# A decoder trunk layer on eight cores: the first phase reordered, and one weight unit's lower part moved to GpSimd

## The chip, the cores and the metric

One program runs on all 8 cores of one Trainium2 chip. Each core has TensorE (PE), VectorE (DVE), ScalarE (ACT), GpSimd (POOL) and a queue of DMA issues (SP). The metric is the device time of the slowest core, in microseconds. Less is better.

## The reference, cut to what matters

One layer of a hybrid decoder trunk over 2048 tokens of width 1024: an adaLN-modulated norm, one input projection into a state-space mixer (group A) and a gated MLP over chunks (group B), an output projection, and a second sub-layer with a gated MLP. The change is in the beginning of the first sub-layer:

```python
c_act = jax.nn.silu(c)
mod = (c_act @ ada_w[l] + ada_b[l])[:, None, :]
sh1, sc1, g1, sh2, sc2, g2 = jnp.split(mod, N_MOD, axis=-1)
h = rmsnorm(x, norm1_g[l]) * (1 + sc1) + sh1
proj = h @ w_in
z, xbc, dt_raw, gm = jnp.split(proj, [...], axis=-1)
xbc = jax.nn.silu(causal_dwconv(xbc, conv_w, conv_b))
```

## The kernel before

**Tiles.** A core owns 256 tokens and recomputes the B and x parts of the projection for the seven tiles ahead of its own, because the state of the scan runs over all of them. The loop counter is `r`: tile 0 to tile 6 are such tiles, tile 7 is the core's own. A tile has ten projections `q` (two of B, eight of x), each of 128 output columns. Every fp32 product is made of three: activation and weight are split into an upper part (`h_hi`, `wx_hi`, made by ACT) and the rest (`h_lo`, `wx_lo`, made by DVE or POOL), so a projection is 8 rows of depth times 3 = 24 matmuls (L1542). Weights come in units of 1 MB; units 0 to 4 (`wx`) stay resident and serve B, x0/x1, x2/x3, x4/x5, x6/x7. Unit 4 serves projections 8 and 9 of each tile.

**First phase** (up to about 65 us). Shift and gain of the first norm need `c_act @ ada_w`, which comes in 8 chunks (`ada_raw`). For chunk `c`, DVE multiplies and adds four of the eight depth rows (`chunk_sum`, L1003 and L1006), PE takes the other four and the sum (`row_first`, L1631 and L1633), ACT copies the row (`mod_row_of`, L603), PE turns it into columns (`columns_first`, L1641), DVE adds bias and gain (`first_mods`, `first_gain`). With them depth row `k` of tile 0 becomes `h`: DVE scales x (`scale_first_x`, L1027), ACT adds the shift twice (`first_h`, L609 and L610), DVE takes the lower part (`low_first_h`, L1034), POOL masks the first columns (`mask_first_h`, L518), and PE multiplies it at once into the step sizes and the two B projections (`products_first`, L1660 and L1542).

**Norm of a later tile.** For tile `r`: ACT squares x (`squares_x`, L578), POOL adds the squares over depth (`reduce`, L477, four instructions), PE sums over partitions (`stat`, L1612), DVE takes the reciprocal root in nine steps (`x_rstd`, L893 to L864), POOL scales x (`norm_h`, L486), ACT makes upper part and full value (`high_h`, L588 and L590), POOL the lower part and the mask (`split_h`, L495 and L500). Only then may PE begin the tile (`h_ready`).

**Order.** Every engine runs its own list, written out by hand, and waits on semaphores. On POOL the order is mask of tile 0, reduce(1), norm_h(1), reduce(2), split_h(1). On DVE the nine steps of x_rstd(1) lie between the convolutions (L1071) of projections 3 to 5 of tile 0, and the lower parts of units 2, 3 and 4 (`low_w`, L1057, in quarters of 512 columns) behind those of projections 0 to 3, 5 and 6. The list `QUARTERED` names the units whose lower part DVE makes in quarters, and for which PE waits by quarters. `ON_GPSIMD` holds those that POOL makes whole (L509).

**Loads.** SP issues in order; a raw buffer has three places, so unit `n` waits until the lower part of unit `n-3` has been made.

Of the kernel before, what the change touches and what calls it, by code (L numbers as in the profile page):

```python
# [71 lines left out]
QUARTERED = (0, 1, 2, 3, 4)  # L72
# [44 lines left out]
MOD_TILE = 4  # L117
MOD_PARTS = {5: (0, 5), 6: (5, 10), 7: (10, 16)}
# [18 lines left out]
def build_program():  # L137
# [18 lines left out]
    with ctx:  # L156
# [244 lines left out]
        def _(sp):  # L401
# [52 lines left out]
        def _(pool):  # L454
# [15 lines left out]
            def reduce(r):  # L470
# [3 lines left out]
                for step, (to, half, count) in enumerate(SSUM_PARTS):  # L474
                    if step > 1:
# [36 lines left out]
            def mask_first_h():  # L512

                pool.wait_ge(const_in, 16 * 3)
                for k in range(KD):
                    pool.wait_ge(h0_lo, k + 1)
                    for t in (h_hi[0], h_lo[0]):
                        G.tensor_scalar(t[:, k, 0:HALO], t[:, k, 0:HALO].bitcast(F32), mask[:, 1:2], None, ALU.mult  # L518
                                        ).then_inc(h0_g, 1)
                pool.wait_ge(h0_g, 2 * KD)  # L520
                pool.sem_inc(h_ready, 2)

            mask_first_h()
            reduce(1)
            for r in range(1, R + 1):
# [5 lines left out]
                if r == 1:  # L531
                    split_h(r)
# [9 lines left out]
        def _(act):  # L542
# [62 lines left out]
            def first_h(k):  # L605

                act.wait_ge(xs0_ok, k + 1)
                x = x_raw[0][:, k, 0:PW]
                A.activation(h_hi[0][:, k, 0:PW], x, ACT.Identity, bias=mod(M_SH1, k)).then_inc(hhi_ok, 1)  # L609
                A.activation(x, x, ACT.Identity, bias=mod(M_SH1, k)).then_inc(h0_full, 1)  # L610
# [75 lines left out]
            squares_x(1)  # L686

            for q in range(NCONV):
# [10 lines left out]
                if r < R:  # L699
# [11 lines left out]
                    if r == 0 and 5 <= i < 8:  # L711
                        high_h(1, ((0, 1, 2), (3, 4, 5), (6, 7))[i - 5])
# [127 lines left out]
        def _(dve):  # L840
# [89 lines left out]
            def dt_rest(r, n):  # L930
# [26 lines left out]
                else:  # L957
                    V.tensor_tensor(da[:, 0:nch, :], t, rows[:, 1:2, :].broadcast_to([P, nch, NH]), ALU.mult
# [9 lines left out]
            def beside(r, i, gap):  # L968
# [19 lines left out]
            def dt_weights():  # L988

                dve.wait_ge(a_exp, 1)  # L990
                V.tensor_scalar(rows[:, 1, :], rows[:, 1, :], -1.0, None, ALU.mult).then_inc(a_ok, 1)
                dve.wait_ge(a_ok, 1)
                dve.wait_ge(wdt_h, 1)
                V.tensor_tensor(wdt_parts[:, :, 1, :], wdt_raw[:], wdt_parts[:, :, 0, :].bitcast(F32), ALU.subtract
                                ).then_inc(wdt_l, 1)

# [25 lines left out]
            def scale_first_x(k):  # L1022

                x = x_raw[0][:, k, 0:PW]
# [1004 lines left out]
```

## Time and profile before

| what | us |
|---|---|
| timed runs | 761.0, 762.19, 764.15; median 762.19 |
| profiled execution | 759.39 |
| its span on the slowest core (core 1) | 758.0 |
| spans of the eight cores | 755.8 to 758.0 |
| busy: PE, DVE, ACT, POOL | 716.3 (94%), 548.5 (72%), 395.6 (52%), 219.0 (29%) |

The profile gives the busy time of every engine, the granted clock of PE in tenths, the chain of work that ended last, and every instruction with its start, its duration and what ended the idle time before it. PE's records overlap, since matmuls are pipelined: the distance between two starts is the cost of one. One matmul of fp32 shows as two records where neither operand is split.

### The profile page before, as it was taken

To read this page: it belongs to the slowest core of one execution; us is meant where nothing else is said; L and a number is where in the kernel's file an instruction comes from. 1 tells how busy PE (TensorE), PEld (TensorE's weight loads), DVE (VectorE), ACT (ScalarE), POOL (GpSimd) and SP (SyncE) were. 2 spreads that over 40 slices of the span, in tenths; PEclk is the share of its full clock that TensorE was granted. 3 is DMA by queue.
4 is the path that set the end of the run, shared out by engine and by line. 5 is a ranking of instruction groups with operands and counts; after the bars stand their busy time and mean duration, and the time that the engine had idled before them with its cause. 6 is when DMAs were issued, how large, how long until landed. Compare 5 with 4: busy or idle time off the path is not lost.

```text
span 758.0 us, 16149 instructions; the slowest of 8 cores (755.8 to 758.0 us)
## 1 busy us (share of the span) xinstructions
PE 716.3 (94%) x5401; PEld 662.5 (87%) x5401; DVE 548.5 (72%) x1119; ACT 395.6 (52%) x620; POOL 219.0 (29%) x217
## 2 busy tenths in 40 slices
PE   2898789999999999999999999999999999999994
PEld 0457779989999989999989889999999999999993
DVE  2566977889887589887657865789889876755443
ACT  2227739384848466655463643455547555445430
POOL 0023446253535345415143666760000000000000
PEclk9898889999999999999999999999999999999997
DMA  8963131604040323124131137244644655435611
GB/s 232 336 222 118 52 109 60 224 2 168 1 169 1 126 100 112 57 73 152 57 112 46 67 127 211 109 167 168 228 163 148 221 194 194 156 121 187 190 40 57
DMA packets 22656, 99.98 MB, mean 132 GB/s; under 512 B 1968, under 2 KB 10416, under 8 KB 13232
## 3 DMA queue, kind: packets, MB, share of 16 engines
q1 hardware_dynamic: 22576, 98.95, 38.9%
q8 instruction: 46, 0.75, 0.4%
q14 instruction: 34, 0.28, 0.1%
HBM read 97.89 MB, written 1.06 MB: 131 GB/s over the span
## 4 chain that ended last, share of the span: by engine, by line
PE 77%; DVE 11%; issue 6%; ACT 3%; DMA 1%; POOL 1%; DVEq 1%; SPq 0%; ACTq 0%; POOLq 0%
PE banks L1542 56%; PE bank L1542 3%; DVE acc L1071 3%; PE banks L1703 2%; DVE adasum L1049 2%; PE banks L1631 2%; PE banks L1679 2%; PE bank L1593 2%; DMA ada_raw<-ada_first 1%; PE banks L1760 1%; PE banks L1737 1%; PE bank L1619 1%; PE banks L1633 1%; ACT x_raw L590 1%; PE banks L1746 1%
## 5 line engine op out<-in xcount | busy, mean ns | idle before, releaser
L1542 PE MATMUL banks<-h_hi,wx_hi 128*128 128x260 f32 (+1 forms) x640 | 195.0, 305 | 4.4 <-DVE wx_lo L1057 2.9
L1542 PE MATMUL banks<-h_hi,wx_lo 128*128 128x260 f32 (+1 forms) x640 | 184.2, 288 | 0.0
L1542 PE MATMUL banks<-h_lo,wx_hi 128*128 128x260 f32 (+1 forms) x640 | 184.0, 287 | 0.0
L1071 DVE SCALAR_TENSOR_TENSOR acc<-banks,vecs_sb,acc 128x256 f32<-128x256 f32 (+1 forms) x246 | 117.6, 478 | 51.2 <-ACT acc L625 40.1
L1542 PE MATMUL banks<-h_hi,w_hi 128*128 128x258 f32 (+1 forms) x512 | 149.1, 291 | 0.0
L1542 PE MATMUL banks<-h_hi,w_lo 128*128 128x258 f32 (+1 forms) x512 | 144.8, 283 | 0.0
L1542 PE MATMUL banks<-h_lo,w_hi 128*128 128x258 f32 (+1 forms) x512 | 144.7, 283 | 0.0
L1542 PEld LDWEIGHTS banks<-h_hi,wx_hi 128*128 128x128 f32 x640 | 123.3, 193 | 8.8 <-issue 8.2
L1542 PEld LDWEIGHTS banks<-h_lo,wx_hi 128*128 128x128 f32 x640 | 123.9, 194 | 2.3 <-issue 2.2
L1542 PEld LDWEIGHTS banks<-h_hi,wx_lo 128*128 128x128 f32 x640 | 123.5, 193 | 0.0
L561 ACT ACTIVATE w_hi<-raw 128x2048 fp32r<-128x2048 f32 (+1 forms) x59 | 103.8, 1762 | 31.8 <-PE banks L1542 16.1
L509 POOL TENSOR_TENSOR w_lo<-raw,w_hi 128x512 fp32r<-128x512 f32 x60 | 89.1, 1516 | 86.2 <-ACT w_hi L561 86.2
L1057 DVE TENSOR_TENSOR w_lo<-raw,w_hi 128x2048 fp32r<-128x2048 f32 (+1 forms) x44 | 89.7, 2044 | 16.9 <-ACT w_hi L561 16.7
L1542 PEld LDWEIGHTS banks<-h_hi,w_hi 128*128 128x128 f32 x512 | 96.7, 189 | 2.6 <-issue 2.3
L1542 PEld LDWEIGHTS banks<-h_lo,w_hi 128*128 128x128 f32 x512 | 97.0, 189 | 1.5 <-issue 1.4
L1542 PEld LDWEIGHTS banks<-h_hi,w_lo 128*128 128x128 f32 x512 | 96.8, 189 | 0.0
L625 ACT ACTIVATE acc<-banks,vecs_sb 128x256 f32<-128x256 f32 (+1 forms) x82 | 45.6, 557 | 76.1 <-PE banks L1542 75.9
L539 POOL TENSOR_TENSOR x<-x,rst 128x258 f32<-128x258 f32 x2 | 1.5, 776 | 247.0 <-DVE x L1532 247.0
L486 POOL TENSOR_TENSOR x_raw<-x_raw,rst 128x520 f32<-128x520 f32 (+1 forms) x28 | 33.0, 1211 | 90.6 <-DVE rst L864 90.6
L495 POOL TENSOR_TENSOR h_lo<-x_raw,h_hi 128x260 fp32r<-128x260 f32 (+1 forms) x56 | 44.1, 791 | 39.9 <-ACT x_raw L590 39.4
L477 POOL TENSOR_TENSOR x_sq<-x_sq 128x520 f32<-128x520 f32 (+3 forms) x28 | 38.1, 1369 | 16.1 <-ACT x_sq L578 14.1
L636 ACT ACTIVATE xT<-acc 128x256 f32<-128x256 f32 (+1 forms) x78 | 32.3, 414 | 14.6 <-DVE acc L1071 13.9
(314 smaller groups left out, 1473.3 us busy)
## 6 DMA issues: line engine op xcount, KB each, us to landing
raw<-units SPq DMA_DIRECT2D x64, 1024.0 KB, 5.0
raw<-units SPq DMA_DIRECT2D x16, 704.0 KB, 4.2
ada_raw<-ada_first SPq DMA_DIRECT2D x8, 1024.0 KB, 18.8
x_raw<-x_pre SPq DMA_DIRECT2D x7, 1040.0 KB, 8.7
x_raw<-x_own SPq DMA_DIRECT2D x1, 1048.0 KB, 5.8
x<-x_own SPq DMA_DIRECT2D x1, 1032.0 KB, 11.0
out<-x SPq DMA_DIRECT2D x4, 258.0 KB, 2.6
wsT<-ws_t SPq DMA_DIRECT2D x1, 512.0 KB, 4.5
```

The costliest lines, as they stand in the source:

```text
L477: G.tensor_tensor(x_sq[:, to:to + count, 0:w], x_sq[:, to:to + count, 0:w], x_sq[:, to + half:to + half + count, 0:w], ALU.add).then_inc(s ...
L486: G.tensor_tensor(x, x, rst[:, 0:w].unsqueeze(1).broadcast_to([P, KD // XN_PARTS, w]), ALU.mult).then_inc(xn_ok, 1)
L495: G.tensor_tensor(lo[:, k, 0:w], x_raw[r % 2][:, k, 0:w], hi[:, k, 0:w].bitcast(F32), ALU.subtract).then_inc(hlo_ok, 1)
L509: ins = G.tensor_tensor(lo[:, part], raw[:, n % RAW, part], hi[:, part].bitcast(F32), ALU.subtract)
L561: A.activation(hi[:, 0:size], raw[:, n % RAW, 0:size], ACT.Copy).then_inc(w_hi_ok, 1)
L625: A.activation(acc[:, q % 4, 0:t], bank[q % 3][:, HALO:HALO + t], ACT.Identity, bias=vec("cb", j), scale=vec("cw", 36 + j)).then_inc(tap_o ...
L636: A.activation(dst, acc[:, q % 4, 0:t], ACT.Silu).then_inc(silu_ok, 1)
L1049: V.scalar_tensor_tensor(out=part, in0=new_rows, scalar=c_act[:, k:k + 1], in1=part, op0=ALU.mult, op1=ALU.add).then_inc(ada_ok, 1)
L1057: ins = V.tensor_tensor(lo[:, c], raw[:, n % RAW, c], hi[:, c].bitcast(F32), ALU.subtract)
L1071: ins = V.scalar_tensor_tensor(out=a[:, 0:t], in0=bank[q % 3][:, lo:lo + t], scalar=vec("cw", 12 * (2 - back) + j), in1=a[:, 0:t], op0=ALU ...
L1542: ins = T.matmul(out, w, a, start=first and n == 0, stop=last and n == 2)
L1593: ins = T.matmul(bank[7][:, 0:w], wdt[:, 2 * NH * k:2 * NH * k + P], a[r % 2][:, k, 0:w], start=k == 0 and a is h_hi, stop=k == KD - 1 and ...
```

## The change

Four things are done.

1. PE begins with five matmuls of `ones` on 512 columns, with two more in chunk 0 and three in chunk 1 (`WARM`). Their result is overwritten.
2. The first phase is put in another order. SP loads chunk 0, x of tile 0 and chunk 1 ahead of weight unit 0, and x of tile 1 behind chunk 5 instead of behind unit 1. The root of tile 0's norm is finished before chunk 2. x is scaled by the root alone, four depth rows at a time; the gain goes into ACT's two instructions. The products of depth row k follow chunk k+3 instead of k+2. Unit 0's lower parts lie among the chunks.
3. Tile 1's squares (ACT), their sum (POOL), its `stat` (PE) and its root (DVE) move into the first phase. ACT makes two depth rows of `high_h(1)` beside each of projections 4 to 7, instead of three, three and two beside 5 to 7.
4. Unit 4 leaves `QUARTERED`: POOL makes its lower part, behind reduce(2) and ahead of split_h(1). PE waits for the whole of it ahead of projection 8.

```diff
-QUARTERED = (0, 1, 2, 3, 4)
+QUARTERED = (0, 1, 2, 3)
+WARM = (5, 2, 3)
+X1_BEHIND, SQUARES_AT = 5, 5
...
-            load(0)
             first_chunk(0)
             sp.dma_start(x_raw[0][:, :, 0:PW], x_pre_d[0]).then_inc(x_in[0], 16)
+            first_chunk(1)
+            load(0)
...
-            for c in range(1, N_ADA):
+            for c in range(2, N_ADA):
                 first_chunk(c)
+                if c == X1_BEHIND:
+                    sp.dma_start(x_raw[1][:, :, 0:PW], x_pre_d[1]).then_inc(x_in[1], 16)
             load(1)
-            sp.dma_start(x_raw[1][:, :, 0:PW], x_pre_d[1]).then_inc(x_in[1], 16)
...
                 if r == 1:
+                    low_w(4)
                     split_h(r)
...
-            for c in range(1, N_ADA):
+            for c in range(3, N_ADA):
                 mod_row_of(c)
                 first_h(c - 1)
+                if c == SQUARES_AT:
+                    squares_x(1)
...
-                    if r == 0 and 5 <= i < 8:
-                        high_h(1, ((0, 1, 2), (3, 4, 5), (6, 7))[i - 5])
+                    if r == 0 and 4 <= i < 8:
+                        high_h(1, (2 * i - 8, 2 * i - 7))
...
-                if r == 0 and 10 <= at < 15:
-                    for n in range(2 * (at - 10), min(2 * (at - 9), RSTD_STEPS)):
-                        x_rstd(1, n)
...
-                x = x_raw[0][:, k, 0:PW]
+                x = x_raw[0][:, 4 * half:4 * half + 4, 0:PW]
                 dve.wait_ge(rst_ok, 1)
-                V.scalar_tensor_tensor(out=x, in0=x, scalar=mod(M_SC1, k), in1=rst[:, 0:PW], op0=ALU.mult, op1=ALU.mult
+                V.tensor_tensor(x, x, rst[:, 0:PW].unsqueeze(1).broadcast_to([P, 4, PW]), ALU.mult).then_inc(xs0_ok, 1)
...
-                if q in (0, 1, 2, 3, 5, 6):
+                if q in (0, 1, 2, 3):
...
-                    if q in (2, 4, 6, 8):
+                    if q in (2, 4, 6):
...
+            def warm(count):
+                for _ in range(count):
+                    T.matmul(bank[0][:, 0:512], ones[:], ones[:, 0:1].broadcast_to([P, 512]), start=True, stop=True)
+            pe.wait_ge(const_ok, 3)
+            warm(WARM[0])
             pe.wait_ge(const_ok, 9)
             for c in range(N_ADA):
                 row_first(c)
-                if c >= 2:
-                    products_first(c - 2)
+                if c >= 3:
+                    products_first(c - 3)
+                elif c == 0:
+                    warm(WARM[1])
                 columns_first(c)
                 if c == 0:
                     stat_first()
+                if c == 1:
+                    warm(WARM[2])
+            products_first(KD - 3)
+            stat(1)
             products_first(KD - 2)
             products_first(KD - 1)
...
-                if q == 3:
-                    stat(1)
```

The order of the lists shows three places. First TensorE at its start, before the change; `adasum` holds the sums of DVE, `x_sq` the squares of tile 0:

```order
L1631 MATMUL banks<-ada_raw,c_act 1x256 x4
L1633 MATMUL banks<-adasum,ones 1x256
L1641 MATMUL banks<-ones,mod_row 128x1 x2
L1650 MATMUL banks<-x_sq,ones 128x260 x8
L1631 MATMUL banks<-ada_raw,c_act 1x256 x4
```

and after it:

```order
L1836 MATMUL banks<-ones 128x512 x5
L1660 MATMUL banks<-ada_raw,c_act 1x256 x4
L1662 MATMUL banks<-adasum,ones 1x256
L1836 MATMUL banks<-ones 128x512 x2
L1670 MATMUL banks<-ones,mod_row 128x1 x2
L1679 MATMUL banks<-x_sq,ones 128x260 x8
```

Matmuls on `ones` now stand ahead of the first chunk and ahead of its columns.

Second, VectorE at the end of the first phase, before the change; `wx_lo_109` is the lower part of unit 1, `acc` the first convolution:

```order
L1027 SCALAR_TENSOR_TENSOR x_raw_93<-x_raw_93,mods,rst 128x260
L1057 TENSOR_TENSOR wx_lo_109<-raw,wx_hi_104 128x512 x2
L1034 TENSOR_TENSOR h_lo_91<-x_raw_93,h_hi_89 128x260
L1057 TENSOR_TENSOR wx_lo_109<-raw,wx_hi_104 128x512 x2
L1071 SCALAR_TENSOR_TENSOR acc<-banks,vecs_sb,acc 128x256 x3
```

and after it:

```order
L1049 TENSOR_TENSOR h_lo_91<-x_raw_93,h_hi_89 128x260
L874 TENSOR_TENSOR rt<-rt,ms 128x260
L1072 TENSOR_TENSOR wx_lo_109<-raw,wx_hi_104 128x512
L876 SCALAR_TENSOR_TENSOR rt<-rt 128x260
L878 SCALAR_TENSOR_TENSOR rst<-rt,rst 128x260
L1072 TENSOR_TENSOR wx_lo_109<-raw,wx_hi_104 128x512
L872 TENSOR_TENSOR rt<-rst 128x260
L1072 TENSOR_TENSOR wx_lo_109<-raw,wx_hi_104 128x512
L880 SCALAR_TENSOR_TENSOR rt<-rt,ms 128x260
L1072 TENSOR_TENSOR wx_lo_109<-raw,wx_hi_104 128x512
L881 SCALAR_TENSOR_TENSOR rst<-rt,rst 128x260
L1086 SCALAR_TENSOR_TENSOR acc<-banks,vecs_sb,acc 128x256 x3
```

The steps of tile 1's root (`rt`, `rst`) lie between the quarters of unit 1, ahead of the first convolution; its first three steps stand just ahead of this piece.

Third, GpSimd behind the last mask of tile 0, before the change; `x_raw_94` and `h_lo_92` belong to tile 1, the second pair of rows on `x_sq` to tile 2:

```order
L477 TENSOR_TENSOR x_sq<-x_sq 128x260
L486 TENSOR_TENSOR x_raw_94<-x_raw_94,rst 128x2x260 x4
L477 TENSOR_TENSOR x_sq<-x_sq 128x2x260 x3
L477 TENSOR_TENSOR x_sq<-x_sq 128x260
L495 TENSOR_TENSOR h_lo_92<-x_raw_94,h_hi_90 128x260 x8
```

and after it:

```order
L522 TENSOR_SCALAR h_lo_91<-h_lo_91,mask 128x4
L492 TENSOR_TENSOR x_raw_94<-x_raw_94,rst 128x2x260 x4
L483 TENSOR_TENSOR x_sq<-x_sq 128x2x260 x3
L483 TENSOR_TENSOR x_sq<-x_sq 128x260
L515 TENSOR_TENSOR wx_lo_112<-raw,wx_hi_107 128x512 x4
L501 TENSOR_TENSOR h_lo_92<-x_raw_94,h_hi_90 128x260 x8
```

Four instructions for unit 4 (`wx_lo_112`) stand between tile 2's sums and tile 1's lower parts.

## Rows read from the trace of the kernel before

**Rows 1.** Busy by window: from:to length, engines' busy (instructions), PEclk, DMA share, GB/s.

```profile
60.00:105.00 45.00, 36.88 (x236) 34.32 (x236) 37.12 (x85) 31.44 (x49) 23.20 (x24) 0.81 0.21 72
105.00:133.00 28.00, 28.00 (x212) 25.82 (x211) 20.11 (x58) 19.73 (x36) 11.52 (x14) 1.00 0.33 115
```

**Rows 2.** The chain in order of time: start, length, engine, tile, line, records.

```profile
30.89 3.50 PE banks L1631 x8
...
37.27 1.82 PE banks L1631 x8
...
53.84 1.82 PE banks L1631 x8
...
62.97 1.31 PE banks L1542 x6
...
115.00 2.91 PE banks L1542 x24
```

**Rows 3.** Busy by window, columns as in rows 1.

```profile
30.00:33.00 3.00, 3.00 (x10) 1.48 (x11) 1.89 (x5) 0.91 (x2) 0.10 (x1) 0.50 0.96 306
...
39.00:42.00 3.00, 3.00 (x19) 2.00 (x19) 1.46 (x6) 1.18 (x3) 0.34 (x1) 1.00 0.94 307
...
93.80:100.40 6.60, 4.78 (x23) 4.50 (x22) 5.34 (x10) 5.68 (x13) 6.32 (x8) 0.50 0.00 0
```

**Rows 4.** SP's issues: start, length, line; chunk 2, then x of tile 1.

```profile
11.48 0.55 SPq L415 DMA_DIRECT2D ada_raw<-ada_first  x1
...
18.49 0.69 SPq L427 DMA_DIRECT2D x_raw<-x_pre  x1
```

**Rows 5.** Issue to landing (last number, us): chunk 2, x of tile 1, x of tile 2.

```profile
ada_raw<-ada_first SPq DMA_DIRECT2D x1, 1024.0 KB, 14.8
...
x_raw<-x_pre SPq DMA_DIRECT2D x1, 1040.0 KB, 31.1
...
x_raw<-x_pre SPq DMA_DIRECT2D x1, 1040.0 KB, 8.7
```

**Rows 6.** The four-term sums of the chunks: ns min/median/max, first and last start.

```profile
L1006 DVE SCALAR_TENSOR_TENSOR adasum<-ada_raw,c_act,adasum x24: 475/481/494, 14.0 to 55.1; 128x256 f32<-128x256 f32 x24
```

**Rows 7.** VectorE in order of time: start, busy, line, tiles [idle before <- releaser].

```profile
59.59 1.28 DVE L1057 TENSOR_TENSOR wx_lo<-raw,wx_hi 128x512 fp32r<-128x512 f32 x2
...
65.82 1.66 DVE L1071 SCALAR_TENSOR_TENSOR acc<-banks,vecs_sb,acc 128x256 f32<-128x256 f32 x3 [2.76 <-ACT acc L625]
...
68.09 2.40 DVE L1057 TENSOR_TENSOR wx_lo<-raw,wx_hi 128x512 fp32r<-128x512 f32 x2
...
85.70 0.42 DVE L864 SCALAR_TENSOR_TENSOR rst<-rt,rst 128x260 f32<-128x260 f32 x1
```

**Rows 8.** GpSimd in order of time, columns as in rows 7.

```profile
86.26 4.68 POOL L486 TENSOR_TENSOR x_raw<-x_raw,rst 128x520 f32<-128x520 f32 x4 [15.26 <-DVE rst L864]
90.91 5.94 POOL L477 TENSOR_TENSOR x_sq<-x_sq 128x520 f32<-128x520 f32 x4
96.81 6.12 POOL L495 TENSOR_TENSOR h_lo<-x_raw,h_hi 128x260 fp32r<-128x260 f32 x8
103.10 0.62 POOL L500 TENSOR_SCALAR h_hi<-h_hi,mask 128x32 fp32r<-128x32 f32 x1 [0.17 <-POOL h_lo L495]
```

**Rows 9.** GpSimd's lower parts of weights in the whole span, columns as in rows 6.

```profile
L509 POOL TENSOR_TENSOR w_lo<-raw,w_hi x60: 1263/1302/3382, 343.0 to 503.6; 128x512 fp32r<-128x512 f32 x60
```

**Rows 10.** ScalarE in order of time: squares of tile 2, last part of tile 1.

```profile
76.70 1.93 ACT L578 ACTIVATE x_sq<-x_raw 128x2080 f32<-128x2080 f32 x1
...
98.06 0.60 ACT L590 ACTIVATE x_raw<-x_raw,mods 128x260 f32<-128x260 f32 x1
```

**Rows 11.** TensorE in order of time: projection 8 of tile 0, start of tile 1.

```profile
96.49 0.56 PE L1542 MATMUL banks<-h_hi,wx_hi 128*128 128x260 f32 x1 [1.82 <-DVE wx_lo L1057]
...
103.19 0.60 PE L1612 MATMUL bank<-x_sq,ones 128*128 128x260 f32 x2
104.41 0.36 PE L1542 MATMUL banks<-h_hi,wx_hi 128*128 128x260 f32 x1 [0.62 <-POOL h_lo L500]
```

More of the change, by code:

```diff
@@ L474, in reduce @@
                 for step, (to, half, count) in enumerate(SSUM_PARTS):
+                    if r == 1 and step == 2:
+                        mask_first_h(5)
                     if step > 1:
@@ L510, in low_w, with mask_first_h @@
                 ins.then_inc(w_lo_ok[0], 1)
[L512 to L523, printed above, removed]
+            def mask_first_h(k):
+                pool.wait_ge(h0_lo, k + 1)
+                for t in (h_hi[0], h_lo[0]):
+                    G.tensor_scalar(t[:, k, 0:HALO], t[:, k, 0:HALO].bitcast(F32), mask[:, 1:2], None, ALU.mult
+                                    ).then_inc(h0_g, 1)
+            pool.wait_ge(const_in, 16 * 3)
+            for k in range(5):
+                mask_first_h(k)
             reduce(1)
+            for k in range(6, KD):
+                mask_first_h(k)
+            pool.wait_ge(h0_g, 2 * KD)
+            pool.sem_inc(h_ready, 2)
             for r in range(1, R + 1):
@@ L995, in dt_weights, with negative_rates @@
                                 ).then_inc(wdt_l, 1)
+            def negative_rates():
+                dve.wait_ge(a_exp, 1)
+                V.tensor_scalar(rows[:, 1, :], rows[:, 1, :], -1.0, None, ALU.mult).then_inc(a_ok, 1)
             def chunk_sum(c, k):
@@ L1290, in _ @@
             for k in range(ADA0_SUMMED):
-                low_w(0, k)
                 chunk_sum(0, k)
-            for n in range(3):
+            first_mods(0)
+            first_gain(0)
+            for k in range(ADA0_SUMMED):
+                chunk_sum(1, k)
+            for n in range(4):
                 x_rstd(0, n)
-            chunk_sum(1, 0)
-            x_rstd(0, 3)
-            chunk_sum(1, 1)
-            first_mods(0)
+            first_mods(1)
             x_rstd(0, 4)
-            chunk_sum(1, 2)
-            first_gain(0)
-            x_rstd(0, 5)
-            chunk_sum(1, 3)
-            x_rstd(0, 6)
+            first_gain(1)
+            for n in range(5, RSTD_STEPS):
+                x_rstd(0, n)
+            for k in range(ADA0_SUMMED):
+                chunk_sum(2, k)
+            scale_first_x(0)
+            low_w(0, 0)
             dt_weights()
-            x_rstd(0, 7)
-            x_rstd(0, 8)
-            scale_first_x(0)
-            for c in range(2, N_ADA):
+            low_first_h(0)
+            for c in range(3, N_ADA):
                 chunk_sum(c, 0)
-                low_first_h(c - 2)
                 chunk_sum(c, 1)
@@ L1315, in _ @@
                 first_gain(c - 1)
-                chunk_sum(c, 3)
-                scale_first_x(c - 1)
+                for k in range(3, ADA0_SUMMED):
+                    chunk_sum(c, k)
+                low_first_h(c - 2)
+                if c == 4:
+                    scale_first_x(1)
+                if c < 6:
+                    low_w(0, c - 2)
+                if c == 6:
+                    negative_rates()
             low_first_h(KD - 2)
@@ L1322, in _ @@
             dve.sem_inc(mod_ok, 1)
-            scale_first_x(KD - 1)
+            x_rstd(1, 0)
+            x_rstd(1, 1)
+            x_rstd(1, 2)
+            low_first_h(KD - 1)
+            x_rstd(1, 3)
             low_w(1, 0)
+            x_rstd(1, 4)
+            x_rstd(1, 5)
             low_w(1, 1)
-            low_first_h(KD - 1)
+            x_rstd(1, 6)
             low_w(1, 2)
+            x_rstd(1, 7)
             low_w(1, 3)
+            x_rstd(1, 8)
             ada_next = 0
@@ L1339, in _ @@
                     token_major(q - 3)
-                if q in (0, 1, 2, 3, 5, 6):
-                    m, quarter = {0: (2, 0), 1: (2, 2), 2: (3, 0), 3: (3, 2), 5: (4, 0), 6: (4, 2)}[q]
+                if q in (0, 1, 2, 3):
+                    m, quarter = {0: (2, 0), 1: (2, 2), 2: (3, 0), 3: (3, 2)}[q]
                     low_w(m, quarter)
```

26 lines of the change are left out of this document (14 added, 12 removed).

## The prediction

> **What bounds the kernel now.** I read the busy time by window first. From 105 us on TensorE is busy without a break: 28.00 of 28.00 us at a granted clock of 1.00 in the window behind the start of tile 1, while every other engine has slack. Ahead of that, from 60 to 105 us, it is busy 36.88 of 45.00 us at a mean clock of 0.81 [rows 1]. What the change does lies wholly ahead of 105 us, so its worth is one number: how much earlier TensorE can begin tile 1, which it does at 104.41 [rows 11]. Behind that point the same instructions follow at the same pace, so the end moves by the same amount.
>
> Then I went back along the chain. At 104.41 TensorE waits for GpSimd's mask of tile 1 [rows 11]. GpSimd runs from 86.26 to there without a break: scaling 4.68, sum of squares of tile 2 5.94, lower parts 6.12, masks [rows 8]. It had been idle for 15.26 us before, until VectorE finished the root of tile 1 at 85.70 + 0.42 [rows 7, 8]. TensorE itself was hardly earlier: projections 8 and 9 end with the statistics at 103.19 + 0.60, since projection 8 stood still until 96.49 for VectorE's lower part of unit 4 [rows 11] and ran with the clock at 0.50, the level of 1.2 GHz [rows 3]. So two chains end within 0.5 us of each other, and both must be shortened. The change does that: it takes the root out of the stretch and the lower part off VectorE.
>
> The first phase is a chain on TensorE too. From chunk 3 to chunk 7 a chunk's step costs (53.84 - 37.27) / 4 = 4.14 us, with the clock at 1.00; chunk 2's step costs 37.27 - 30.89 = 6.38, with the clock at 0.50 for most of it [rows 2, 3].
>
> **The first phase.** Chunk 2 was issued at 11.48 and landed 14.8 later, at 26.3 [rows 4, 5], but TensorE took it at 30.89. In the new order the same megabytes stand ahead of it in the queue, so I keep 26.3; now the root of tile 0 is done before, and chunk 2 waits for nothing else. VectorE's four terms cost 4 x 0.48 [rows 6] and three hand-overs of some 0.1, 2.2 us, beside TensorE's own 1.82 [rows 2]. What is left of a step, 4.14 - 1.82 = 2.3, loses the eight products (24 matmuls in 2.91 [rows 2], so 1.0) and gains some 0.5 of hand-overs: chunk 3 starts at 26.3 + 2.2 + 1.8 = 30.3. In chunk 3 VectorE has to do four rows of x (two instructions of 512 cost 1.28 [rows 7], so 1.3), a quarter of unit 0 (0.64) and one lower part ahead of the sums, which makes this step 1.3 longer than TensorE's own: 5.4. Chunk 4 starts at 35.7, chunk 7 three steps later at 48.1, against 53.84: 5.7 us earlier, and its columns are done at 52.3.
>
> The ten matmuls on `ones` lie ahead of landings, where TensorE is idle. I cost them at nothing, as long as they end before 26.3; a warm one is bounded below by 0 and above by 2 x 0.875, the cost of an L1631 matmul at the low level (3.50 / 4) at twice the columns [rows 2], so the three behind chunk 1 take at most 5.3 us. x of tile 1 goes ahead of chunks 6 and 7 and costs them a place. It used to land at 18.49 + 31.1 = 49.6, last but two [rows 4, 5]; now unit 1 takes that place, and ScalarE needs it at about 52. Three us of cover; what comes later than that counts fully.
>
> **From there to the first convolution.** It began at 65.82 [rows 7]. Now GpSimd sums the squares of tile 1 as soon as ScalarE has them: chunk 5 starts at 35.7 + 4.1 = 39.8, its row is there some 2.5 later, one depth row takes about 1.0 and the squares 1.93 [rows 10], so 45.3, and with the mask of that depth row on GpSimd some 46.5. The sums take 5.94 [rows 8], another mask lies between them, and the statistics come at 53.6 to 54.2 on TensorE (an estimate to half a us). Then VectorE does nine steps of about 0.42 [rows 7], one lower part, four quarters of unit 1 at 0.64 and some hand-overs: 3.7 + 0.4 + 2.6 + 0.3 = 7.0. First convolution at 61.3, 4.5 us earlier. The root, which ended at 86.12, is then done too, and GpSimd scales tile 1 (4.68 [rows 8]) from 61.3 to 66.0, where it was idle.
>
> **Tile 0.** From the first convolution to the squares of tile 2, ScalarE and VectorE have the same list as before: 76.70 - 65.82 = 10.9 us [rows 7, 10]. GpSimd read beside the first pair of unit 2 before (2.40 instead of 1.28 for two quarters [rows 7]) and does so now. The squares end at 61.3 + 10.9 + 1.93 = 74.1. Their x comes 8.7 us after its issue [rows 5], which follows unit 1's last quarter at about 61: 70, in time.
>
> The Trainium skill, "SBUF — State Buffer", section "Who interferes with whom", speaks against giving GpSimd more to read here: a VectorE instruction with both inputs in SBUF and a GpSimd instruction that reads SBUF exclude each other for a whole instruction. The pair at 68.09 agrees with it. By that page one more pair of quarters beside GpSimd's sums would cost another 1.1 us; by the list it is unit 3's second pair, which the path below does not go through.
>
> GpSimd then goes on from 74.1: 0.1 hand-over, sums 5.94, lower part of unit 4, lower parts of tile 1 6.12, then 0.17 and 104.41 - 103.10 = 1.31 to TensorE's start [rows 8, 11]. Before this, GpSimd made no lower part of a weight in this stretch; elsewhere one of 512 columns takes 1.263 to 3.382, median 1.302 [rows 9]. Four are 5.1 at least and 13.5 at most. VectorE has few instructions with two SBUF inputs at that moment, so I take 6.0, close to the median. GpSimd's chain gives a start at 74.1 + 0.1 + 5.94 + 6.0 + 6.12 + 0.17 + 1.31 = **93.7**.
>
> TensorE's own chain: projections 8 and 9 wait for unit 4's lower part, whole, at 86.2. Before, it came by quarters; that cover is gone. Each has 24 matmuls: 2.91 at full clock, 24 x 1.31 / 6 = 5.2 at half [rows 2]. TensorE has stood still just before, as it had before 96.49, when the clock was at 0.50 [rows 3, 11]. I take one projection at half and one at full clock: 86.2 + 5.2 + 2.9 and 1.0 for transposes and statistics give **95.3**, which is later than 93.7 and sets the start. ScalarE made its last part of tile 1 at 98.66 [rows 10]; it is 4.5 us earlier by the shift and waits less for VectorE, which has lost the root and unit 4; below 92 it is not on the path.
>
> **The sum.** 104.4 - 95.3 = 9.1 us. The profiled execution would take 759.4 - 9.1 = 750.3. The median of the runs, 762.2, lies 2.8 above the profiled execution; from it the sum gives 753.1. I predict **753 us**.
>
> **Rivals.**
>
> *GpSimd sets the start, with TensorE warm.* The projections run at 2.9 each, TensorE is ready at 93.0, GpSimd at 93.7: 10.7 us, **751.5**. For it: the wait is shorter than before. Against it: the clock was low in the same place.
>
> *Both projections at half clock.* 86.2 + 10.4 + 2.0 = 98.6: 5.8 us, **756.4**. For it: 93.8 to 100.4 was all low [rows 3]. A GpSimd part near its upper bound gives as much: each us that unit 4 takes beyond 6.0 goes to the end.
>
> *ScalarE doesn't get earlier.* Its list in tile 0 is as long as before, and the root's absence may give it nothing, if its waits only move. With the last part at 98.66 GpSimd needs 0.8 + 0.17 + 1.31 more: 100.9, so 3.5 us, **758.7**. That would be no measurable change.
>
> *Slower: the first phase runs at the low level.* Its new order starves TensorE in chunks 1 to 3, and if the clock stays low through the steps that follow, each costs up to 6.4 instead of 4.14, and more with VectorE's terms behind it. Five such steps are 11.2 us: the start of tile 1 at 106.5, **764.3**. It decides a little beyond four low steps (9.1 / 2.24 = 4.1). Against it: steps 3 to 7 had the same instructions and ran at 1.00 [rows 3], and the matmuls on `ones` are there for it.
>
> **How the numbers follow.** The forecast (752 to 755.5) gets 0.60, GpSimd setting the start 0.15, both at half clock 0.14, ScalarE no earlier 0.06, slower 0.05. The likeliest gives 753. For the range I take the first three and what the bounds of unit 4's part and of the landings add, 749.5 to 758; it leaves out 0.11 and a little. A measurement of this kernel tells about 0.5% from no change, 3.8 us. Faster by more than that are the first three, less their tails: 0.88; within it 0.08; slower 0.04.
>
> **What would show it.** Right: TensorE takes chunk 2 as it lands near 26 and steps on by 4.1 from chunk 4; the first convolution near 61; GpSimd's scaling of tile 1 right behind it; unit 4's lower part between about 80 and 86 in four instructions of 1.3 to 1.5; tile 1 near 95; from there the same 654 us as before. Wrong: clock at 0.50 in the steps of chunks 3 to 7; chunk 2 or unit 1 landing late; GpSimd waiting for ScalarE's squares beyond 75; or an idle TensorE in tile 1, which would mean that the gain is given back behind the start.

## The result and the profile after

The changed kernel takes **756.3 us** in the median of four runs (755.5 to 757.0), the kernel before 761.8 beside it. The ratio is 0.9923, with a 95% interval from 0.9902 to 0.9944: 5.9 us in 762 (the medians themselves lie 5.5 apart). The prediction was 753 us, a gain of 9.1. The sign and the range of 749.5 to 758 hold; the narrower band of its main forecast, 752 to 755.5, does not. The start of tile 1 moved about as far as the prediction said, and nearly half of that was gone at the end.

The profiled execution of the changed kernel took 756.1 us, its span is 754.6, and its slowest core is core 3. TensorE in order of time on that core (start, length, line, records): the first pieces of chunks 2, 3 and 4, the statistics that end tile 0, the start of tile 1. They answer to [rows 2, 11].

```profile
27.03 1.89 PE L1660 MATMUL banks<-ada_raw,c_act 128*1 128x256 f32 x8 [2.15 <-DMA ada_raw<-ada_first]
...
30.93 1.89 PE L1660 MATMUL banks<-ada_raw,c_act 128*1 128x256 f32 x8
...
36.25 1.02 PE L1660 MATMUL banks<-ada_raw,c_act 128*1 128x256 f32 x4
...
93.46 0.60 PE L1641 MATMUL bank<-x_sq,ones 128*128 128x260 f32 x2
95.15 0.36 PE L1571 MATMUL banks<-h_hi,wx_hi 128*128 128x260 f32 x1 [1.09 <-POOL h_lo L506]
```

Chunk 2 now waits for its DMA alone (2.15 us of idle time), no longer for the root. Tile 1 starts at 95.15 on this core; it was 104.41 on the slowest core before.

VectorE on core 3, in order of time: the first convolution, the first pair of quarters of unit 2, and two short steps in tile 1.

```profile
60.76 1.67 DVE L1086 SCALAR_TENSOR_TENSOR acc<-banks,vecs_sb,acc 128x256 f32<-128x256 f32 x3
...
63.33 3.36 DVE L1072 TENSOR_TENSOR wx_lo<-raw,wx_hi 128x512 fp32r<-128x512 f32 x2
...
107.03 1.25 DVE L956 TENSOR_SCALAR dt_b<-dt_b 128x32 f32<-128x32 f32 x1
108.20 1.25 DVE L957 TENSOR_SCALAR dt_s<-dt_e 128x32 f32<-128x32 f32 x1
```

GpSimd on core 3, answering to [rows 8]: scaling of tile 1, sums of tile 2, unit 4, the last lower part of tile 1 with its masks, and the scaling of tile 2.

```profile
60.99 5.15 POOL L492 TENSOR_TENSOR x_raw<-x_raw,rst 128x520 f32<-128x520 f32 x4 [3.35 <-DVE rst L881]
74.91 5.04 POOL L483 TENSOR_TENSOR x_sq<-x_sq 128x520 f32<-128x520 f32 x4 [8.77 <-ACT x_sq L587]
79.92 5.51 POOL L515 TENSOR_TENSOR wx_lo<-raw,wx_hi 128x512 fp32r<-128x512 f32 x4
...
93.17 0.74 POOL L501 TENSOR_TENSOR h_lo<-x_raw,h_hi 128x260 fp32r<-128x260 f32 x1 [0.25 <-ACT x_raw L599]
94.08 0.37 POOL L506 TENSOR_SCALAR h_hi<-h_hi,mask 128x32 fp32r<-128x32 f32 x1 [0.17 <-POOL h_lo L501]
94.42 0.37 POOL L506 TENSOR_SCALAR h_lo<-h_lo,mask 128x32 fp32r<-128x32 f32 x1
104.69 4.72 POOL L492 TENSOR_TENSOR x_raw<-x_raw,rst 128x520 f32<-128x520 f32 x4 [9.90 <-DVE rst L881]
```

Its last lower part waits for ScalarE (L599 is the line of ScalarE's last step on a depth row of x), where before GpSimd itself was late.

The windows of [rows 1] on core 3 (columns as there), and TensorE's waits from 95 to 345 us (us in total, times, longest):

```profile
60.00:105.00 45.00, 36.52 (x278) 33.75 (x277) 38.11 (x87) 28.53 (x46) 22.18 (x23) 1.00 0.37 124
105.00:133.00 28.00, 27.06 (x213) 25.64 (x212) 21.86 (x50) 21.76 (x39) 16.78 (x18) 1.00 0.30 103
```

```profile
PE banks L1708 <- DVE xdec L1114: 2.6, 4, 0.8
PE bank L1622 <- DVE ms L910: 1.2, 3, 0.5
PE banks L1571 <- POOL h_lo L506: 1.1, 1, 1.1
PE bank L1726 <- DVE later_da L984: 0.9, 3, 0.4
```

Before, TensorE was busy 28.00 of 28.00 us from 105 on; now it has gaps there, and VectorE ends them (the row on GpSimd's `h_lo` is the wait at the very start of tile 1). Such gaps stood before too, behind that window of 28 us: from tile 1 to tile 7 TensorE on core 3 waited 2.1 us for VectorE before the change and 4.7 after. `xdec`, the longest of these waits, is x of a tile turned into rows of tokens and weighted; the weights need the step sizes dt. To see how much the gaps are worth I took from the trace of every core the moment at which each tile's dt product starts (the first matmul of L1593 before, L1622 after), some 3 us into the tile. The differences are the lengths of the tiles, and the rest goes to TensorE's last instruction. Means over the eight cores, in us:

| | start in tile 1 | tile 1 | tile 2 | tile 3 | tile 4 | tile 5 | tile 6 | from there to the end |
|---|---|---|---|---|---|---|---|---|
| before | 105.0 | 38.4 | 39.3 | 38.2 | 41.7 | 39.8 | 38.3 | 404.5 |
| after | 96.7 | 39.8 | 39.3 | 38.8 | 41.7 | 39.9 | 39.0 | 405.3 |

So the start is 8.3 us earlier, and 3.9 are lost behind it in stretches whose instructions the change hardly touches: 1.4 in tile 1, 0.6 in tile 3, 0.8 in tile 6, 0.8 behind tile 7 and 0.3 in the others (from unrounded means). Tile 1 took 38.4 on every core before; tile 3 took 38.2 on every core before and 38.8 on every core after. That is no scatter: something in the tile runs differently. Some other means mix lengths that differ by core: tile 2 takes from 38.8 to 39.9 before and from 38.9 to 40.4 after, tile 6 either 37.8 to 37.9 or 38.9 to 39.0 before.

One remark for the numbers below: on the chip of the four runs that keep GpSimd still or hold it back, and in some executions of the run without the scaling, part of the cores had a lower granted clock and the times are longer; there the tiles are read from cores whose clock was 1.00 in them.

### The profile page after: what moved, and what is told of

Same layout as the page of the kernel before. It is cut to its first block, busy times and chain, and to the rows that moved or that the text cites. A ratio compares the mean times of both kernels' runs of the same rounds, so it can differ in the third digit from the quotient of the medians.

```text
span 754.6 us, 16176 instructions; the slowest of 8 cores (749.8 to 754.6 us)
## 1 busy us (share of the span) xinstructions
PE 716.0 (95%) x5421; PEld 658.7 (87%) x5421; DVE 555.4 (74%) x1109; ACT 398.6 (53%) x620; POOL 223.4 (30%) x221
## 3 DMA queue, kind: packets, MB, share of 16 engines
q1 hardware_dynamic: 22576, 98.95, 39.2%
HBM read 97.89 MB, written 1.06 MB: 131 GB/s over the span
## 4 chain that ended last, share of the span: by engine, by line
PE 66%; DVE 16%; issue 9%; ACT 4%; DMA 3%; DVEq 1%; SPq 1%; ACTq 0%
PE banks L1571 50%; DVE acc L1086 4%; PE bank L1571 3%; DVE adasum L1064 3%; DMA ada_raw<-ada_first 3%; PE banks L1732 2%; PE bank L1622 2%; PE banks L1708 1%; PE banks L1789 1%; PE banks L1766 1%; DVE wx_lo L1072 1%; PE bank L1648 1%; DVE dt_p L967 1%; DVE y_lo L1288 1%; ACT h_hi L597 1%
## 5 line engine op out<-in xcount | busy, mean ns | idle before, releaser
L1571 PE MATMUL banks<-h_hi,wx_hi 128*128 128x260 f32 (+1 forms) x640 | 192.2, 300 | 4.4 <-DVE acc L1086 3.0
L1571 PE MATMUL banks<-h_hi,wx_lo 128*128 128x260 f32 (+1 forms) x640 | 181.6, 284 | 0.0
L1571 PE MATMUL banks<-h_lo,wx_hi 128*128 128x260 f32 (+1 forms) x640 | 181.6, 284 | 0.0
L1571 PEld LDWEIGHTS banks<-h_hi,wx_hi 128*128 128x128 f32 x640 | 120.8, 189 | 8.3 <-issue 7.5
L1571 PEld LDWEIGHTS banks<-h_lo,wx_hi 128*128 128x128 f32 x640 | 121.2, 189 | 2.3 <-issue 2.2
L1571 PEld LDWEIGHTS banks<-h_hi,wx_lo 128*128 128x128 f32 x640 | 120.9, 189 | 0.0
L1072 DVE TENSOR_TENSOR w_lo<-raw,w_hi 128x2048 fp32r<-128x2048 f32 (+1 forms) x44 | 89.8, 2046 | 18.2 <-ACT w_hi L570 18.0
L1571 PEld LDWEIGHTS banks<-h_hi,w_hi 128*128 128x128 f32 x512 | 96.7, 189 | 2.6 <-issue 2.3
L483 POOL TENSOR_TENSOR x_sq<-x_sq 128x520 f32<-128x520 f32 (+3 forms) x28 | 36.9, 1329 | 21.3 <-ACT x_sq L587 19.4
L646 ACT ACTIVATE xT<-acc 128x256 f32<-128x256 f32 (+1 forms) x78 | 32.5, 416 | 19.4 <-DVE acc L1086 18.8
```

What stands on the lines that cost most here:

```text
L646: A.activation(dst, acc[:, q % 4, 0:t], ACT.Silu).then_inc(silu_ok, 1)
L1072: ins = V.tensor_tensor(lo[:, c], raw[:, n % RAW, c], hi[:, c].bitcast(F32), ALU.subtract)
L1571: ins = T.matmul(out, w, a, start=first and n == 0, stop=last and n == 2)
```

## The experiments

**Theory A:** VectorE's chain of short steps on dt (18 steps of 128x32 that mostly need each other; three stand some 5 us behind the marker of the tile, the other 15 begin 8.6 to 9.8 us behind it) is blocked by GpSimd instructions that read SBUF at the same time. How much it loses depends on how the two fall against each other; the change has moved them. **Rivals:** VectorE enters tile 1 late and TensorE waits for that; or the loss belongs to one edit, such as unit 4.

**No matmuls on `ones`.**

```
-WARM = (5, 2, 3)
+WARM = (0, 0, 0)
```

> The changed kernel without its ten matmuls on ones. Theory (the gain comes from the order of the first phase, the matmuls only keep the clock up): in the changed kernel chunks 2 to 7 are bounded by landings and by VectorE at steps of 3.94 us, so at most chunks 0 to 2 run at the lower level, each step from chunk 3 on stays at 3.9 to 4.2, start of tile 1 at 95 to 96.5, time 756 to 757.5. Rival (without them the clock stays at 0.50 for several steps): a low step was 6.38 us against 4.14 before, five of them put the start of tile 1 at 106 and the time at 764 to 767.

758.8 us, ratio 0.9971 (0.9954 to 0.9989). The start marker, the first matmul of the dt product in tile 1, is at 97.9 in the mean, 1.2 later than in the changed kernel, and TensorE ends 2.0 later. Core 1 from 27 to 52 us, first without the matmuls and then with them (columns as in rows 1):

```profile
27.00:52.00 25.00, 23.54 (x106) 11.96 (x107) 18.20 (x47) 11.14 (x20) 7.81 (x12) 0.80 0.96 333
```

```profile
27.00:52.00 25.00, 22.44 (x125) 12.92 (x124) 19.74 (x48) 13.61 (x24) 10.84 (x17) 1.00 0.95 321
```

Without them the clock is at its lower level for part of chunks 2 and 3, and on cores 0 to 2 chunk 4 begins at 36.8 to 39.4 instead of 33.3 to 34.7; behind it the step is 3.94 again. The landings of the chunks scatter by core: on core 3 chunk 4 even begins earlier, at 34.0 instead of 36.3, and in the mean of the eight it is 1.6 later. So the rival with five low steps falls, and the theory, which had them worth no more than 1 us or so, was low: by the traces they are worth some 2. The ratios alone say 3.7, with an interval of about 1.6 to 5.7.

**Unit 4 back on VectorE** (otherwise the changed kernel).

```
-QUARTERED = (0, 1, 2, 3)
+QUARTERED = (0, 1, 2, 3, 4)
...
-                    low_w(4)
...
-                if q in (0, 1, 2, 3):
+                if q in (0, 1, 2, 3, 5, 6):
...
-                    if q in (2, 4, 6):
+                    if q in (2, 4, 6, 8):
```

> The changed kernel with the lower part of the fifth weight unit back on VectorE. Theory (the unit on GpSimd is worth something because VectorE's tile 0 is full): VectorE has two pairs of quarters more, 2.4 us each, in front of projection 8, which waits for them; GpSimd is done 5.5 us sooner but then waits for ScalarE; start of tile 1 97 to 99 instead of 95.2, time 758 to 760. Rival (ScalarE's last part of tile 1, at 93.0 in the changed kernel, sets the start whoever makes unit 4): start at 95 to 96, time 756 to 757.

755.9 us, ratio 0.9937 (0.9917 to 0.9957): not to be told from the changed kernel. The start marker is at 97.2, 0.5 later; the tiles are a little shorter (39.0 instead of 39.8 in tile 1, 38.4 instead of 38.8 in tile 3, 38.1 instead of 39.0 in tile 6), the stretch behind them longer (405.3 to 408.3). The time is the rival's, but its cause is not: on every core ScalarE and GpSimd are done before TensorE begins tile 1, and TensorE begins it without a wait; on seven of the eight it had stood 1.5 us for VectorE's unit 4 in projection 8. With the root gone from tile 0, VectorE has nearly enough room for unit 4.

**Unit 4 alone** (the kernel before with that edit only: the reverse of the diff above, `low_w(4)` behind the sums of tile 2).

> The kernel before with only the fifth unit's lower part moved to GpSimd (first phase, root of tile 1 and x of tile 1 as before). Theory (the parts need each other): GpSimd is free for it only at 86.3 + 4.7 + 5.9 = 96.9, has it at 102.4 and the lower parts of tile 1 at 108.5; TensorE's projections 8 and 9 end at about 109; the start of tile 1 is at 110 instead of 104.4, the time 5 to 6 us above the kernel before, ratio 1.007. Rival (each edit gives its own share): VectorE is freed of 4.8 us, ratio 0.995 to 0.998.

767.1 us, ratio 1.0090 (1.0068 to 1.0113); the marker of tile 1 is at 110.4 against 105.0. The edit needs the early root; alone it costs about what was worked out.

**Delay** (three idle matmuls ahead of tile 1).

```
+                if q == PER:
+                    for _ in range(3):
+                        T.matmul(bank[q % 3][:, 0:512], ones[:], ones[:, 0:1].broadcast_to([P, 512]), start=True, stop=True)
```

> The changed kernel with three idle matmuls of 512 columns on TensorE at the start of tile 1 (2.7 us of delay; the result is the same). Theory A (the gain of 9.2 us at the start of tile 1 is partly given back because VectorE enters the tile some 1.8 us late and TensorE then waits for it): VectorE catches up during the delay, and the end moves by less than 1.5 us, to 756 to 757.8. Theory B (the give-back has nothing to do with VectorE's lateness at the start): the end moves by the whole 2.7, to 758.5 to 759.5.

759.6 us, ratio 0.9973 (0.9954 to 0.9991), too wide for 1.5 against 2.7. (Theory A of this expectation is VectorE's late entry, the first rival above.) The ratios put it 3.8 above the changed kernel, with an interval of about 1.7 to 5.9; the profiled execution is the fastest of its runs, and by its trace the marker is 2.0 later and the end 1.4; tile 1 takes 39.2. By the end alone, late entry would pass. VectorE does enter tile 1 late in the changed kernel: against the marker (core 0, with core 3 before), its first convolution step in the tile is 1.4 us later than before. But its first dt step (L941) is at +5.29 against +5.12: it has caught up by then. The 1.25 us steps come after that. And with the delay VectorE enters as before (first convolution step at +0.98 in both), yet tile 1 takes 39.2 and not 38.4. So the lateness is at most a part of the 1.4 us; by theory A the 0.6 that the delay gives back comes from another phase of the two engines.

**GpSimd kept still in tiles 1 to 5**, in both kernels. Left out of the computation are the scaling of x and the lower parts of h for tiles 2 to 6.

```
             def norm_h(r):
+                if 1 < r < R:
+                    pool.sem_inc(xn_ok, XN_PARTS)
+                    return
             def split_h(r):
+                if 1 < r < R:
+                    pool.wait_ge(hhi_ok, KD * (r + 1))
+                    pool.wait_ge(hfull_ok, KD * r)
+                    pool.sem_inc(hlo_ok, KD)
+                    pool.sem_inc(h_ready, 2)
+                    return
```

> The kernel before, with GpSimd's scaling and lower parts of h for tiles 2 to 6 left out (it only passes the signals on), so that in tiles 1 to 5 GpSimd reads no SBUF beside VectorE's short steps on dt; its sums of squares stay. Theory A (those reads block VectorE's steps, and by chance more so in the changed kernel, which is where its gain is given back): each of tiles 1 to 5 loses up to 1 to 2 us, time 755 to 759. It is to be set against the same cut in the changed kernel. Theory B (the give-back has another cause): tiles stay at 38.4, 38.9 to 39.9, 38.2, 41.7, 39.7.

> The changed kernel with the same cut. Theory A: tiles 1 to 5 take the same time as in the cut kernel before, to 0.2 us each, so the 8 to 9 us by which tile 1 starts earlier are still there at tile 6, and the time is 7 to 8.5 us below that of the cut kernel before. Theory B: tile 1 still takes 1.5 and tile 3 still 0.6 longer than in the cut kernel before, and the difference of the times stays at about 5.5.

The kernel before took 783.2 beside them. Ratios 0.9964 (0.9936 to 0.9993) and 0.9867 (0.9824 to 0.9910): one kernel is now 8.5 us below the other by the medians (781.3 and 772.8), with a wide interval. The tiles on cores 0 to 3 say it sharply: before 38.2, 38.4, 38.0, 41.5, 38.3, after 38.4, 38.4, 38.0, 41.5, 38.4, the same on four cores to 0.1. Tiles 1 to 5 together, which differed by 2.4 us (197.3 and 199.7), now differ by 0.3 (194.4 and 194.7). One step of the dt chain in tiles 1 to 5, grouped (ns least/median/greatest, first and last start): the kernel before, the changed kernel, and the changed kernel with GpSimd still.

```profile
L946 DVE TENSOR_TENSOR dt_q<-dt_s x5: 1057/1060/1067, 116.2 to 274.4; 128x32 f32<-128x32 f32 x5
```

```profile
L957 DVE TENSOR_SCALAR dt_s<-dt_e x5: 169/170/1249, 108.2 to 269.2; 128x32 f32<-128x32 f32 x5
L963 DVE TENSOR_TENSOR dt_q<-dt_s x5: 604/1056/1066, 110.4 to 270.6; 128x32 f32<-128x32 f32 x5
L967 DVE SCALAR_TENSOR_TENSOR dt_p<-dt_p,dt_q x30: 173/194/805, 111.8 to 275.5; 128x32 f32<-128x32 f32 x30
```

```profile
L966 DVE TENSOR_SCALAR dt_s<-dt_e x5: 175/175/178, 109.5 to 266.7; 128x32 f32<-128x32 f32 x5
L972 DVE TENSOR_TENSOR dt_q<-dt_s x5: 192/193/193, 110.6 to 267.8; 128x32 f32<-128x32 f32 x5
L976 DVE SCALAR_TENSOR_TENSOR dt_p<-dt_p,dt_q x30: 180/188/194, 111.4 to 272.4; 128x32 f32<-128x32 f32 x30
```

The square of s (`dt_q`) costs 0.19 us by itself and 1.06 beside GpSimd. The edit also makes GpSimd an earlier feeder of TensorE, but that is no rival here: in the whole kernels TensorE waited for GpSimd in none of tiles 2 to 7, on any core. Theory A is shown for tiles 1 to 5. The runs also show that the kernel before lost to the same thing, some 3 us, and the changed kernel 5.

The whole kernels say the same without leaving anything out: the later the dt chain ends, the longer the tile. Tile 1 takes 38.4 on all cores of the kernel before, where the chain ends 17.0 us behind the marker. In the changed kernel and in the runs with unit 4 back or with the delay it takes 39.0 to 39.2 wherever the chain ends at 17.6 to 17.7, and 39.9 to 40.0 wherever it ends at 18.2 to 18.4.

**Only the scaling left out** (the first half of that edit, changed kernel).

> The changed kernel with only GpSimd's scaling of tiles 2 to 6 left out; its lower parts of h and sums of squares stay. It tells the two reads apart. If the scaling does all the blocking: tiles 1 to 5 take 38.4, 38.4, 38.0, 41.5, 38.4 as in the kernel where both were left out, time 751 to 753. If the lower parts do it too: tile 1 loses the 1.5 us of the two first steps of the dt chain that stand beside the scaling, the others keep part of their excess (39 to 39.5 for tiles 2 and 5, 38.4 for tile 3), time 753 to 755. If neither: 756.

Two of its executions, 755.2 and 754.8, can be set beside the changed kernel; that gives no interval. Tiles 1 to 5 take 39.0, 38.9, 38.1, 41.8, 40.1 on every core. The same steps (L966, L970 are those of L963, L967 above):

```profile
L966 DVE TENSOR_TENSOR dt_q<-dt_s x5: 192/192/194, 108.9 to 267.7; 128x32 f32<-128x32 f32 x5
L970 DVE SCALAR_TENSOR_TENSOR dt_p<-dt_p,dt_q x30: 179/193/689, 109.7 to 272.7; 128x32 f32<-128x32 f32 x30
```

The first steps are free, the later ones still reach 0.69: the scaling blocks the chain's beginning, the lower parts of h its middle. Both do it, as the middle one of the three outcomes has it, though tile 1 lost 0.9 instead of 1.5 and tile 5 nothing.

**Holding GpSimd back** until the dt chain is done, whole kernels, changed and before.

```
             def norm_h(r):
+                if r > 1:
+                    pool.wait_ge(da_ok, r)
...
                 norm_h(r)
-                if r > 1:
-                    split_h(r)
                 if r < R:
                     reduce(r + 1)
                 if r == 1:
                     low_w(4)
-                    split_h(r)
+                split_h(r)
...
-                    if i == 5 and 0 < r < R - 1:
+                    if i == 3 and 0 < r < R - 1:
...
-                    elif r and 1 <= i < 5:
+                    elif r and 5 <= i < 9:
```

> The changed kernel, whole, with GpSimd's preparation of the next tile (tiles 2 to 7) held back until VectorE's dt chain of the running tile is done, some 18 us into the tile; sums of squares ahead of the lower parts, ScalarE's parts at the convolutions 5 to 8. Theory A: the dt chain runs unblocked, tile 1 takes 38 instead of 39.9, tile 2 38 instead of 39 to 40, time 751 to 754. Theory B: tiles as in the changed kernel, 756. It ends above 758 if GpSimd, which then works without a break from 18 to some 36 us into a tile of 39, comes late for the next tile.

> The kernel before with the same hold. Theory A: its tiles were blocked less by chance (38.4 where the changed kernel has 39.9), so it gains less, 0 to 3 us: 758 to 762, and the changed kernel with the hold is 7 to 9 us faster than it. Theory B: it stands to the changed kernel with the hold as before, 5.5 us above.

Slower: 794.9 and 803.0 beside 783.2, ratios 1.0152 (1.0109 to 1.0195) and 1.0267 (1.0232 to 1.0302). The dt chain ran free (`dt_q` at 192 to 194 ns in tiles 1 to 5 on core 1), but TensorE waited for GpSimd's masks at the start of six tiles; core 1, changed kernel, 95 to 355 us:

```profile
PE banks L1571 <- POOL h_lo L508: 18.7, 6, 3.8
```

The hold cost more than it saved: both forecasts of a gain missed. The two kernels stand 8.1 us apart, the distance that theory A named, but this does not bear on it. In both of them TensorE waits for GpSimd at six tile starts, 18.1 to 19.4 us in all on every core, so GpSimd and not the dt chain sets the length of the tiles.

**The root earlier**, so that the scaling is done ahead of the dt chain; **one late unit held** on GpSimd until VectorE's root of the group norms is done; and both.

```
-                    if i == 5 and 0 < r < R - 1:
+                    if i == 4 and 0 < r < R - 1:
...
-                    if i == 9 and r < R - 1:
+                    if i == 8 and r < R - 1:
...
-                if r < R - 1 and at >= 28:
+                if r < R - 1 and at >= 25:
```

```
             def low_w(m):
+                if m == N_RES + S_U + 3:
+                    pool.wait_ge(g_ok, 1)
```

> The changed kernel, whole, with the root of each next tile some 3 to 6 us earlier (squares right behind ScalarE's last part at the fourth convolution, statistics behind the ninth projection instead of the tenth), so that GpSimd's scaling of the next tile ends at about +4 to +8 us of a tile, ahead of VectorE's dt chain, which begins at +8.6. Theory A (the chain's short steps are blocked by GpSimd's reads): tile 1 takes 38.4 to 39 instead of 39.9, the other tiles lose 0 to 1 us each, time 752 to 755. Theory B (the tiles' excess does not come from the scaling; the lower parts do it alone): tiles as in the changed kernel, 756. If the earlier root takes VectorE's time from the convolutions that end a tile, TensorE waits there and it is slower, 758 or more.

> The changed kernel, whole, with GpSimd's lower part of one late weight unit (the last one ahead of the output projection) held back until VectorE has its first gated column behind the root of the group norms. In the changed kernel two steps of this root took 1.86 and 2.98 us beside that unit, 0.76 before. Theory A: they take 0.76 again, the stretch behind tile 7 is 1 us shorter, 404.1 instead of 405.0, time 755 to 755.5, which is within what the measurement tells; the trace decides. Theory B (the steps are long for another reason): 405.0, no change. If TensorE then waits for the held unit, 405.5 to 407.

> Both of these edits together. Theory A: the gains add, 751 to 754, 8 to 10 us below the kernel before, which is what the start of tile 1 had promised. Theory B: 756 as the changed kernel.

With the early root 767.4, ratio 1.0076 (1.0057 to 1.0095): tiles 2, 3 and 5 take 41.7, 41.2, 43.5. TensorE on core 0 waits for VectorE's token rows:

```profile
PE banks L1705 <- DVE xdec L1111: 10.0, 10, 1.6
```

The scaling did get out of the way: the dt chain's 18 steps take 4.7 to 4.9 us in all, where they took 5.8 to 7.2 in the changed kernel. But the chain begins later in a tile. The root now stands among the convolutions that end a tile, and GpSimd's sums fell beside other short steps: `wgt` and `later_da` (the weights of the token rows and a sum for the later tiles) took 1.09 and 1.32 us in tile 2. The collisions were moved, not removed.

With the held unit 755.6, ratio 0.9927 (0.9911 to 0.9942), as the changed kernel. The two last steps of the root, in the kernel before (core 3), in the changed kernel (core 3) and with the hold (core 0):

```profile
483.19 0.76 DVE L863 SCALAR_TENSOR_TENSOR rt<-rt,ms 128x258 f32<-128x258 f32 x2
483.86 0.76 DVE L864 SCALAR_TENSOR_TENSOR rst<-rt,rst 128x258 f32<-128x258 f32 x2
```

```profile
479.19 1.86 DVE L880 SCALAR_TENSOR_TENSOR rt<-rt,ms 128x258 f32<-128x258 f32 x2
480.98 2.98 DVE L881 SCALAR_TENSOR_TENSOR rst<-rt,rst 128x258 f32<-128x258 f32 x2
```

```profile
477.38 0.96 DVE L882 SCALAR_TENSOR_TENSOR rt<-rt,ms 128x258 f32<-128x258 f32 x2
478.26 0.76 DVE L883 SCALAR_TENSOR_TENSOR rst<-rt,rst 128x258 f32<-128x258 f32 x2
```

They are short again, so they had been blocked. Still the stretch behind the marker of tile 7 takes 405.0 us on most cores, against 405.1 without the hold and 404.1 before the change: the unit now runs beside the scaling of z, which takes 4.60 instead of 3.47, and TensorE waits 0.6 for the unit. Both edits together gave 767.9, ratio 1.0083 (1.0056 to 1.0110). No version was faster than the changed kernel beyond the intervals.

## Why the prediction was right, and where it was not

*The first phase: right.* Chunk 2 at 27.0 (26.3 predicted), chunk 3 at 30.9 (30.3), the long step 5.3 (5.4), chunk 4 at 36.3 (35.7), chunk 7 at 48.1 (48.1) on core 3. The other cores have chunk 7 between 44.7 and 47.8, where chunk 2 began earlier, at 23.5 to 26.2; so part of the match is the core's. The matmuls on `ones` cost nothing, as booked, but their use, some 2 us by the traces, had no term; it was only an argument against the slower rival.

*First convolution: right*, 60.8 for 61.3; GpSimd scales tile 1 right behind it, at 61.0, where 61.3 was said. *Squares of tile 2*: end at 74.8 for 74.1. *Unit 4*: 5.5 us for 6.0, done at 85.4 for 86.2. The pair of unit 2 beside GpSimd took 3.36 us, where the rows had 2.40; the step said the same as before, and it was 1 us too small.

*Tile 0's end: right sum, wrong steps.* The forecast 95.3 came from one projection at half clock. On core 3 the clock was 1.00, TensorE was done at 94.06, and the step that set the start was one booked as "not on the path": ScalarE's last part, said to be "below 92", ended at 93.03, and GpSimd's last lower part and masks ran behind it until 94.79. Two misses of about 1 us in opposite directions gave 95.15; that part is luck. The wait had been booked to the wrong engine, too: projection 8 did not wait for unit 4. On core 3 unit 4 was done at 85.43 and TensorE stood until 86.91 for VectorE's token rows (`xdec`); on every core projection 8 began 1.7 us or more behind unit 4. On core 1 the window from 85 to 96 shows a clock of 0.84, so the low clock was no phantom either: there alone TensorE itself set the start, at 96.1, the latest of the eight.

*What the unit's move is worth: mis-stated.* The text treated both edits as needed ("both must be shortened"). With unit 4 back on VectorE the time is the same within the interval; the early root freed nearly enough of VectorE. The other way round, unit 4 without the early root is a loss.

*"Behind that point the same instructions follow at the same pace": wrong.* This is the step that failed. The start moved by 9.3 us on the slowest cores and 8.3 in the mean; the end moved by 4.4 in the mean of the profiled cores, 5.9 by the measured ratio. 3.9 were given back, a loss for which the sum had no term: 2.4 of them in tiles 1 to 5, where leaving out GpSimd's scaling and lower parts brings both kernels to the same total within 0.3. The mechanism had been cited, from the Trainium skill, "SBUF — State Buffer", section "Who interferes with whom": a VectorE instruction with two SBUF inputs and a GpSimd instruction that reads SBUF exclude each other for a whole instruction. The runs agree: `dt_q` has two such inputs and takes 1.06 us beside GpSimd, 0.19 without. In the prediction the rule was applied to unit 3's quarters in tile 0 alone. The same rows stood in the trace of before, in a stretch that TensorE's 28.00 of 28.00 made look immune, though it was one window of 28 us. The list of what would show the prediction wrong did name the sign, an idle TensorE in tile 1.

*The number: inside the range, for another reason than any rival's.* The measured 756.3 is the figure of the rival with both projections at half clock (756.4), but that did not happen: from 85 to 96 us the clock was 1.00 on seven cores and 0.84 on core 1. The start moved nearly as forecast, and the loss behind it moved the time up from 753; the range had been drawn for other causes.

What stays open: that the losses in tile 6 (0.8) and behind tile 7 (0.8) have the same cause rests on the rows; for tile 6 no run tried it, and behind tile 7 (the 1.86 and 2.98 us above) the hold only moved the collision. For tile 6 the rows are strong: before, the chain took 6.7 to 6.8 us on three cores, whose tile 6 took 38.9 to 39.0, and 5.8 on the other five, with 37.8 to 37.9; in the changed kernel it takes 6.7 on all eight, with 38.9 to 39.2, and wherever the tile is long the step `dt_s` takes 1.2 to 1.3 us instead of 0.17. Why the phase of the changed kernel is worse than that of the kernel before wasn't found; the runs show that other phases of the same code give 38.4, 39.0, 39.2 or 39.9 in tile 1.

## What to carry to other kernels

A stretch in which TensorE is busy throughout is not yet a stretch whose length is fixed: if its feeders sit close behind it, a shift of the start changes how they meet, and some of the gain goes there. Before adding up an early start one to one, look in the steady stretch for instructions of one form with two durations far apart: these are the places that a shift will re-deal. Spacing the two engines by hand helps only if neither is then late for its next consumer.

## What was not expected of the hardware

A VectorE instruction with one SBUF input was blocked as well: the two TENSOR_SCALARs of 128x32 at 107.03 and 108.20 took 1.25 us each beside GpSimd's scaling, and 0.17 where GpSimd was still. The cost does not go with the size of the VectorE instruction but with GpSimd's: 1.06 to 1.25 beside the scaling, whose pieces take 4.72 / 4 = 1.18, and up to 0.8 beside lower parts of 0.75. Which engine yields also changed from one kernel to the next: the two last steps of the root of the group norms took 0.76 each beside the same unit before, and 1.86 and 2.98 after. Each of these rows is two instructions, and their starts show the difference, alike on all eight cores. Before, VectorE's instructions start 0.34 us apart without a gap; GpSimd's first piece begins 0.14 to 0.18 ahead of these steps, VectorE's four instructions stay at 0.42, and the piece is stretched to 2.8. After, the second instruction starts 0.53 behind the first, GpSimd's piece begins between the two, and from there it is VectorE that is stretched, to 1.33 and 1.53. The gap is there with the held unit as well (core 0), when GpSimd is idle; what makes it was not found. That it decides who yields is read from the rows and was not tried.
